# Query latent and query heads with the tokens stationary, latent norm by products of ones, two early conv tiles

## What was changed

The query latent and the query heads are computed with 64 token columns stationary and the weights streamed, in two halves of the partitions that are then turned (and, for the latent, added) by a product with an identity; ScalarE copies the rows in between. The latent's sum of squares is computed already spread, by a stationary block of ones, so that the root and the reciprocal are over 128x512 and the four spreading products go. On TensorE the second mod_tile of mod1 stands ahead of the query latent's sum of squares, and mod_sum(1) ahead of the turning of the heads. VectorE's add_tile(1, 3) and add_tile(1, 4) stand earlier. Two conv tiles instead of four are loaded ahead of the wait on the layer 0 dots, and each conv tile has a semaphore of its own.

```diff
 RELEASED_AT = {tile: n for n, tile in enumerate(RELEASED)}
 BESIDE = {"wq1": 1, "mod6": 1 + TPW}
-CIN_FIRST, CIN_EARLY = 2, 4
+CIN_FIRST, CIN_EARLY = 2, 2
 CIN_TILES = 3 * TPW
...
+        r_ckv = ckv_sq[:, 1, :]
...
-        r_ckv = sb("r_ckv", [P, KB])
+        fold_wide = sb("fold_wide", [P, QS])
...
+        hq_rows, q_rows = work[:, 0:Q_LORA], work[:, Q_LORA:2 * Q_LORA]
...
                 if k == CIN_EARLY:
                     e.wait_ge(S["dots"], NT - 3)
-                e.dma_start(big[:, k * TILE:(k + 1) * TILE], cin_t[k]).then_inc(S[f"cin_landed{k // TPW}"], 16)
+                e.dma_start(big[:, k * TILE:(k + 1) * TILE], cin_t[k]).then_inc(S[f"cin_landed{k}"], 16)
             stream("mod5")
             e.wait_ge(S["key_scores"], len(GROUP_AT[0]))
...
+            g.tensor_tensor(fold_wide[:], ident[:, 0:QS], ident[:, QS:2 * QS], ALU.add).then_inc(S["wide"], 1)
...
                 lo = c % strips * ROPE
                 ins = mm(PS[lo:lo + ROPE, 6, :], w1[:, c, P:P + ROPE], xa[:, c, :], start=c < strips, stop=c >= NC - strips)
             ins.then_inc(S["kr_strips"], 1)
+            e.wait_ge(S["ckv_sq"], KVC)
+            for m in range(KVC):
+                ins = mm(PS[:, 0, :], ones[:, 0:1].broadcast_to([P, P]), ckv_sq[:, m, :], start=m == 0, stop=m == KVC - 1)
+            ins.then_inc(S["ckv_ss"], 1)
+
             qx = slice(T, T + WIN)
-            for c in range(NC):
-                ins = mm(PS[:, 7, 2 * QS:3 * QS], w1[:, c, 0:P], xa[:, c, qx], start=c == 0, stop=c == NC - 1)
-            ins.then_inc(S["ring_used"], 2)
+
+            def hq_half_sums(w, lo, n):
+
+                for i in range(HC):
+                    for s in range(2):
+                        ins = mm(PS[s * QS:(s + 1) * QS, 1, lo:lo + n], xa[:, s * HC + i, qx], w[:, s * HC + i, 0:n],
+                                 start=i == 0, stop=i == HC - 1)
+                return ins
+
+            e.wait_ge(S["x_scaled"], 1)
+            hq_half_sums(w1, 2 * P, P).then_inc(S["ring_used"], 2)
             e.wait_ge(S["kr_parts"], 1)
             mm(PS[0:ROPE, 6, :], const("fold"), kr_parts, start=True, stop=True).then_inc(S["kr_out"], 1)
-            w = tile("q0", 0)[:].rearrange("p (c n) -> p c n", c=NC)
-            for m in range(2):
-                for c in range(NC):
-                    ins = mm(PS[:, 7, m * QS:(m + 1) * QS], w[:, c, m * P:(m + 1) * P], xa[:, c, qx], start=c == 0,
-                             stop=c == NC - 1)
+            hq_half_sums(tile("q0", 0)[:].rearrange("p (c n) -> p c n", c=NC), 0, 2 * P).then_inc(S["hq_sums"], 1)
+            mod_tile(1, 0)
+            e.wait_ge(S["hq_rows"], 1)
+            e.wait_ge(S["wide"], 3)
+            for m in range(QC):
+                ins = mm(PS[:, 7, m * QS:(m + 1) * QS], hq_rows[:, m * P:(m + 1) * P], fold_wide[:], start=True, stop=True)
             ins.then_inc(S["hq_out"], 1)
-            mod_tile(1, 0)
-
-            e.wait_ge(S["ckv_sq"], KVC)
-            for kc in range(KB):
-                for m in range(KVC):
-                    ins = mm(PS[:, 0, kc:kc + 1], ckv_sq[:, m, kc * P:(kc + 1) * P], ones[:, 0:1], start=m == 0,
-                             stop=m == KVC - 1)
-            ins.then_inc(S["ckv_ss"], 1)
+            mod_tile(1, 1)
             e.wait_ge(S["hq_sq"], 1)
-
-            e.wait_ge(S["x_scaled"], 1)
             for m in range(QC):
                 ins = mm(PS[0:QS, 1, 0:1], hq_sq[:, m, :], ones[:, 0:1], start=m == 0, stop=m == QC - 1)
             ins.then_inc(S["hq_ss"], 1)
-            mod_tile(1, 1)
-            e.wait_ge(S["ckv_r"], 1)
-            for kc in range(KB):
-                ins = mm(PS[:, 2, kc * P:(kc + 1) * P], r_ckv[:, kc:kc + 1].broadcast_to([P, P]), ident, start=True, stop=True)
-            ins.then_inc(S["ckv_spread"], 1)
-            e.wait_ge(S["hq_r"], 1)
-            mm(PS[:, 1, 0:QS], r_hq[0:QS, :].broadcast_to([QS, P]), ident[0:QS, 0:QS], start=True, stop=True)\
-                .then_inc(S["hq_spread"], 1)
-
+
+            e.wait_ge(S["ckv_rt"], 1)
             w = [tile("p", k)[:].rearrange("p (c n) -> p c n", c=NC) for k in range(2)]
             for c in range(NC):
                 for k in range(2):
                     ins = mm(PS[k * WIN:(k + 1) * WIN, 0, 0:CH], xa[:, c, qx], w[k][:, c, :], start=c == 0, stop=c == NC - 1)
             ins.then_inc(S["ring_used"], 3)
+            e.wait_ge(S["hq_r"], 1)
+            mm(PS[:, 1, 0:QS], r_hq[0:QS, :].broadcast_to([QS, P]), ident[0:QS, 0:QS], start=True, stop=True)\
+                .then_inc(S["hq_spread"], 1)
             e.wait_ge(S["kvb_landed"], 16)
             e.wait_ge(S["ckv_n"], 1)
...
             e.wait_ge(S["qb_landed"], 16)
             e.wait_ge(S["hq_n"], 1)
+            for c in range(QC):
+                for s in range(2):
+                    ins = mm(PS[s * QS:(s + 1) * QS, 1, 0:Q_LORA], hq[:, c, :], qbw[:, c, s * Q_LORA:(s + 1) * Q_LORA],
+                             start=c == 0, stop=c == QC - 1)
+            ins.then_inc(S["q_sums"], 1)
+            mod_sum(1)
+            e.wait_ge(S["q_turnable"], 1)
+
+            def turn_queries(out_, a, n):
+
+                s, a = divmod(a, Q_LORA)
+                return mm(out_, q_rows[:, a:a + n], ident[:, s * QS:(s + 1) * QS], start=True, stop=True)
+
             for j in range(PAIRS):
-                for c in range(QC):
-                    ins = mm(PS[:, 1, j * QS:(j + 1) * QS], qbw[:, c, j * P:(j + 1) * P], hq[:, c, :], start=c == 0, stop=c == QC - 1)
+                turn_queries(PS[:, 1, j * QS:(j + 1) * QS], j * P, P)
             for h in range(HEADS):
-                a = HEADS * NOPE + h * ROPE
-                for c in range(QC):
-                    ins = mm(PS[0:ROPE, 2, h * QS:(h + 1) * QS], qbw[:, c, a:a + ROPE], hq[:, c, :], start=c == 0, stop=c == QC - 1)
+                ins = turn_queries(PS[0:ROPE, 2, h * QS:(h + 1) * QS], HEADS * NOPE + h * ROPE, ROPE)
             ins.then_inc(S["q_out"], 1)
-            mod_sum(1)
             e.wait_ge(S["pooled"], 1)
             mm(PS[0:ROPE, 0, 0:T], rconst("rot"), kr[0:ROPE, T:KV], start=True, stop=True).then_inc(S["kr_rot"], 1)
...
             norm_spread(1, NT)
             e.wait_ge(S["xf"], 2)
             for which in range(3):
-                e.wait_ge(S[f"cin_landed{which}"], 16 * TPW)
                 for k in range(TPW):
+                    e.wait_ge(S[f"cin_landed{which * TPW + k}"], 16)
                     if which < 2:
                         ins = product(cin[:, which * TPW + k], k, 4 + which, xf, NT)
                     else:
...
                 act(ckv_sq[:, m, :], PS[:, 4 + m, :], ACT.Square).then_inc(S["ckv_sq"], 1)
             e.wait_ge(S["kr_strips"], 1)
             act(kr_parts, PS[:, 6, :], ACT.Copy).then_inc(S["kr_parts"], 1)
+            e.wait_ge(S["ckv_ss"], 1)
+            act(r_ckv, PS[:, 0, :], ACT.Sqrt, bias=eps[:], scale=1.0 / KV_LORA).then_inc(S["ckv_rt"], 1)
             e.wait_ge(S["kr_out"], 1)
             act(kr_sq[0:ROPE, :], PS[0:ROPE, 6, :], ACT.Square).then_inc(S["kr_sq"], 1)
+            e.wait_ge(S["hq_sums"], 1)
+            act(hq_rows, PS[:, 1, 0:Q_LORA], ACT.Copy).then_inc(S["hq_rows"], 1)
             e.wait_ge(S["hq_out"], 1)
             act(hq_sq, PS[:, 7, 0:QC * QS], ACT.Square).then_inc(S["hq_sq"], 1)
-            e.wait_ge(S["ckv_ss"], 1)
-            act(r_ckv[:], PS[:, 0, 0:KB], ACT.Sqrt, bias=eps[:], scale=1.0 / KV_LORA).then_inc(S["ckv_rt"], 1)
             e.wait_ge(S["hq_ss"], 1)
             act(r_hq[0:QS, :], PS[0:QS, 1, 0:1], ACT.Sqrt, bias=eps[0:QS, :], scale=1.0 / Q_LORA).then_inc(S["hq_rt"], 1)
             for j in range(PAIRS):
                 e.wait_ge(S["kn_out"], j + 1)
                 act(ksq[:, j, :], PS[:, 4 + j, :], ACT.Square).then_inc(S["kn_sq"], 1)
+            e.wait_ge(S["q_sums"], 1)
+            act(q_rows, PS[:, 1, 0:Q_LORA], ACT.Copy).then_inc(S["q_turnable"], 1)
             e.wait_ge(S["q_out"], 1)
             for k in range(2):
                 lo = k * 64
...
             for m in range(KVC):
                 e.wait_ge(S["ckv_sq"], m + 1)
                 ts(ckv[:, m, :], PS[:, 4 + m, :], const("kvag")[:, m:m + 1], None, ALU.mult).then_inc(S["ckv_copied"], 1)
+            e.wait_ge(S["ckv_rt"], 1)
+            ch(v_.reciprocal(r_ckv, r_ckv))
             e.wait_ge(S["rope_landed"], 16)
             e.wait_ge(S["kr_sq"], 1)
             ts(kr[0:ROPE, :], PS[0:ROPE, 6, :], rconst("kgr"), None, ALU.mult).then_inc(S["kr_copied"], 1)
+            e.wait_ge(S["ckv_copied"], KVC)
+            tt(ckv, ckv, r_ckv.unsqueeze(1).broadcast_to([P, KVC, KV]), ALU.mult).then_inc(S["ckv_n"], 1)
+            add_tile(1, 2)
             e.wait_ge(S["hq_sq"], 1)
             for m in range(QC):
                 ins = ts(hq[:, m, :], PS[:, 7, m * QS:(m + 1) * QS], const("qag")[:, m:m + 1], None, ALU.mult)
             ins.then_inc(S["hq_copied"], 1)
-            add_tile(1, 2)
-            e.wait_ge(S["ckv_rt"], 1)
```

(8 more changed lines are left out.)

## The program it belongs to

```python
def mla_queries(h_q, q_a_norm, q_b_w, q_norm):            # h_q: 384 wide
    q = (rmsnorm(h_q, q_a_norm) @ q_b_w).reshape(B, L, N_HEADS, QK_HEAD)   # 8 x (64 + 32)
    return rmsnorm(q, q_norm)

def mla_keys_values(h_kv, kv_a_norm, kv_b_w, k_norm):
    ckv, k_rope = h_kv[..., :KV_LORA], h_kv[..., KV_LORA:]                 # 256 and 32 wide
    kv = (rmsnorm(ckv, kv_a_norm) @ kv_b_w).reshape(B, L, N_HEADS, QK_NOPE + V_HEAD)
    ...

def even_mixer(xm, xmc, ...):
    h = xm @ w_in
    ...
    y = jnp.concatenate([attn, multiscale_pool(h_pool, pool_w, pool_scale)], axis=-1) @ w_out

def short_conv_mixer(xm, w_in, conv_w, w_out):            # w_in: 1024 x 3072, the "cin" tiles
    h = xm @ w_in
    ...

def peer_ffn(xm, wq, keys, u_tab, v_tab):
    ...
    u = jnp.take(u_tab, eid, axis=0)                      # 128 rows of each table for every token
    a = jax.nn.gelu(jnp.einsum('cd,ced->ce', xc, u), approximate=False)
    coef = (g * a.astype(jnp.float32)).astype(xc.dtype)
    return jnp.einsum('ce,ced->cd', coef, jnp.take(v_tab, eid, axis=0))
```

## The kernel as it stood

| what | value |
|---|---|
| median of 3 runs | 494.0 us |
| profiled execution, its own time / span of its slowest core | 494.4 us / 492.6 us |
| spans of the eight cores | 484.4 to 492.6 us |
| TensorE busy / VectorE busy | 386.0 us (78%) / 236.4 us (48%) |
| bytes moved, mean rate | 160.30 MB, 325 GB/s |
| chain of waits, share of the span | DMA 42%, TensorE 35%, issue 8%, VectorE 7% |
| latent products L601 on that chain | 42.53 to 60.07 us |
| latent sum of squares L626 on that chain | 2.22 us |
| one reciprocal of 128x512 on VectorE (L1142) | 3,354 ns |
| mod5 tiles' landing, last DMA of the conv stage on that chain | at 357.49 us |

### Its profile

The page is one execution under the profiler, slowest core; times in us unless marked ns, Lnnn a source line. Parts: engine busy times, 40 slices in busy tenths (PEclk is TensorE's granted clock), DMA queues, the critical chain, the costliest instruction groups (busy, mean ns, idle before and its releaser), DMA issues.

```text
span 492.6 us, 5110 instructions; the slowest of 8 cores (484.4 to 492.6 us)
## 1 busy us (share of the span) xinstructions
PE 386.0 (78%) x1898; PEld 150.0 (30%) x1898; DVE 236.4 (48%) x511; ACT 91.4 (19%) x239; POOL 71.4 (14%) x95
## 2 busy tenths in 40 slices
PE   3767999999999788678788987389769576776773
PEld 1203375724482321311111211123345222222220
DVE  0334125878777326376457643212328566533443
ACT  3200010134230220222112211200013022111111
POOL 4000000000000002133232330000100422322330
PEclk9955987886556776566765557569876755555555
DMA  8999999999999999999999999999999999999993
GB/s 234 339 345 343 336 349 344 329 343 349 331 278 284 305 347 341 341 339 339 345 322 336 342 330 334 345 339 341 321 343 342 269 320 347 345 330 341 345 341 124
DMA packets 23101, 160.30 MB, mean 325 GB/s; under 512 B 2564, under 2 KB 2948, under 8 KB 4260
## 3 DMA queue, kind: packets, MB, share of 16 engines
q1 hardware_dynamic: 13428, 90.76, 55.2%
q0 software_dynamic: 9648, 69.21, 41.6%
HBM read 159.83 MB, written 0.13 MB: 325 GB/s over the span
## 4 chain that ended last, share of the span: by engine, by line
DMA 42%; PE 35%; issue 8%; DVE 7%; SPq 3%; ACT 2%; another core or an unknown queue 1%; ACTq 0%; POOLq 0%; DVEq 0%
DMA ring<-uv,index 27%; DMA ring<-mod_t 13%; PE PS L845 5%; PE PS L556 4%; PE PS L601 4%; DVE ring L1385 3%; SPq L388 3%; DMA ring<-uv,halves 2%; PE PS L685 2%; PE PS L658 2%; PE PS L738 2%; PE PS L717 1%; PE PS L714 1%; PE PS L731 1%; PE PS L524 1%
## 5 line engine op out<-in xcount | busy, mean ns | idle before, releaser
L845 PE MATMUL PS<-ring,coef 128*32 128x256 f32 (+1 forms) x392 | 89.3, 725 | 61.1 <-ACT coef L1070 33.2
L1385 DVE CUSTOM_DVE_ANT_0 ring<-ring,PS 128x1024 f32<-128x1024 f32 x66 | 80.6, 1221 | 103.4 <-DMA ring<-uv,index 85.4
L497 POOL DMA_INDIRECT ring<-uv,index x65 | 61.5, 946 | 347.9 <-DVE index L1330 216.3
L1065 ACT ACTIVATE gelus<-dots 128x1 f32<-128x1 f32 x66 | 13.4, 203 | 174.4 <-DVE dots L1385 174.4
L845 PEld LDWEIGHTS PS<-ring,coef 128*32 128x32 f32 (+1 forms) x392 | 12.5, 137 | 104.4 <-ACT coef L1070 55.4
L832 PE MATMUL PS<-x_rows,pick_two 98*128 98x512 f32 x64 | 37.9, 694 | 0.0
L524 PE MATMUL PS<-ring,scol 128*32 128x512 f32 (+1 forms) x192 | 28.2, 709 | 10.9 <-DMA ring<-mod_t 10.9
L832 PE MATMUL PS<-x_rows,pick_row 98*128 98x512 f32 x68 | 34.9, 610 | 0.0
L832 PEld LDWEIGHTS PS<-x_rows,pick_row 98*128 98x128 f32 x68 | 14.8, 270 | 44.1 <-issue 35.6
L556 PE MATMUL PS<-big,xf 128*34 128x512 f32 (+1 forms) x128 | 22.5, 570 | 1.5 <-DVE xf L1302 1.5
L832 PEld LDWEIGHTS PS<-x_rows,pick_two 98*128 98x128 f32 x64 | 15.8, 305 | 24.6 <-issue 24.5
(11 more groups left out here) (255 smaller groups left out, 450.3 us busy)
## 6 DMA issues: line engine op xcount, KB each, us to landing
ring<-mod_t SPq DMA_DIRECT2D x37, 1024.0 KB, 19.0
big<-cin_t SPq DMA_DIRECT2D x12, 1024.0 KB, 19.9
big<-mod_t SPq DMA_DIRECT2D x11, 1024.0 KB, 19.6
ring<-wout_t SPq DMA_DIRECT2D x4, 1024.0 KB, 9.7
ring<-wq_t SPq DMA_DIRECT2D x4, 1024.0 KB, 8.0
ring<-cout_t SPq DMA_DIRECT2D x4, 1024.0 KB, 33.5
big<-wq_t SPq DMA_DIRECT2D x4, 1024.0 KB, 31.3
ring<-win_t SPq DMA_DIRECT2D x3, 1024.0 KB, 33.1
```

The costliest lines, as they stand in the source:

```text
L497: g.indirect_dma_start(ring[slot][:], None, uv[layer], bass.IndirectOffsetOnAxis(ap=index[:, group, col:col + 1], axis=0))\
L845: ins = mm(PS[rows_ * h:rows_ * h + count, 2, 0:cols], band[:, NT - 1 - col:NT - 1 - col + count], ring[TOKEN_AT[n][0]][:, D + h * cols:D ...
L1065: ch(act(gelus[:, n:n + 1], dots[:, n:n + 1], ACT.Gelu))
L1385: v_.tensor_tensor_reduce(out=first, in0=first, in1=PS[:, b:b + 2, :].rearrange("p b t -> p (b t)"), scale=1.0, scalar=0.0, op0=ALU.mult, ...
```

## Forecast, written ahead of the run

TensorE bounds the latent stage, transfers everything from the first gather on. Of 5 to 6 us saved on TensorE, 3.2 us were taken to reach the end, conv tiles near zero: 490.8 us, range 487.2 to 494.6 us.

## Measured

Slower: a run takes 0.61% more time than it did.

The changed kernel took 496.12 us (median of 6 runs, 495.43 to 497.98), the kernel before 493.72 us beside it (6 runs, 492.67 to 495.65). The ratio is 1.0061, with a 95% interval of 1.0039 to 1.0083: slower by 0.6%, some 3 us by the ratio (the medians are 2.4 us apart). The profiled execution took 495.69 us, its slowest core (core 7) 493.9 us.

The account below looks back on a forecast made before the run.

Parts of the forecast that it names:

- The new latent stage saves 5 to 6 us on TensorE: Latent stage, TensorE: 15.0 us of products removed, 9.4 us come back, so the stage is 5 to 6 us shorter.
- Beside the transfers, which are nearly full, 3.2 us of it reach the end: Transfers, 102 to 178 us: filling 324 and 304 GB/s to 341 gives 2.3 + 3.1 us, idle time 1.3; 3.2 taken.
- VectorE's reciprocal over 128x512 ends well before the keys need the latent: Latent stage, VectorE: a reciprocal over 128x512 is added but ends well before the keys need the latent; no size given.
- The two conv tiles that move behind the gathers: Gathers and conv stage: gathers end sooner, conv loads take longer by the same time; near zero in the sum.
- a fixed price for each conv tile behind the gathers: Later rival, layer 0 gathers: no special stretch, each conv tile moved behind costs its own 3 us; no chance given.
- The strongest way to the other side: Gathers: moved conv tiles not paid back, mod5 lands 6 us later, 497 us; slower by over 0.3% had chance 0.11.
- The rival that the shorter latent stage does the harm by itself: Later rival, layer 0: gathers start beside mod4 tiles, take half their transfers, delay the dots; no chance given.

## Review

### Why the prediction was wrong

The main cause of the slowdown is the load of only two conv tiles ahead of the layer 0 gathers instead of four. With the four tiles put back and the rest of the change kept, the kernel took 497.52 us where the kernel before took 501.24 us (ratio 0.9931); with the two tiles alone put into the kernel before it took 508.59 us (ratio 1.0123). Those two ratios multiply to 1.0053, and the whole change, on another chip, has 1.0061. The conv tiles are the 1 MB tiles of the convolution's weights; mod4 are the modulation tiles that TensorE must sum before VectorE's first dot with gathered rows.

*The new latent stage saves 5 to 6 us on TensorE (15.0 us out, 9.4 us back).* Nearly so in its terms. The query latent's products took 3.47 us (3.6 forecast), the heads' products 2.59 us in the timeline (2.7), and the three groups of turning 0.96 + 2.40 us (3.1). But it is smaller on the path: the median over the cores of the start of the output projection went from 146.7 to 144.2 us, 2.5 us, of the first gather from 190.2 to 187.3 us. The 5.65 us between the slowest cores of the two traces (149.80 and 144.15 us) compare a core 1 with a core 7. And where TensorE is early, it meets transfers that are not: on the earliest core before, VectorE had to sum the last mod3 tiles first, waited for their landing, and TensorE then stood for 5.42 us for its copy. The Trainium skill, "TensorEngine Tiling (Array Packing)", section "When to Use Tiling", names this form for a streamed side of at most 64 columns: swap the two sides and tile the columns twice. This case's trace agrees: eight products of 256 streamed columns in two tiles took 2.26 us, where the sixteen of 64 streamed tokens that they replace took 4.42 us.

*Beside the transfers, which are nearly full, 3.2 us of it reach the end, as their slack between 102 and 178 us fills.* The size held for the latent part: with four tiles kept it gave 0.69% (0.46 to 0.92%), which is 3.4 us of 493.7 us. The way to it is shown only in part, and that the two sizes meet may be luck. The rates of 324 and 304 GB/s that the term started from are those of core 1; the mean of the eight cores was 336 GB/s from 102 to 149 us and 322 GB/s from 149 to 178 us, and with the change 340 and 337 GB/s. By 180 us this had brought 0.4 MB more, 1.3 us at 340 GB/s. Where the rest of the 3.4 us comes from no run shows. The range for the whole kernel rested on this term.

*VectorE's reciprocal over 128x512 ends well before the keys need the latent.* It held: it took 3.35 us from 64.70 us on, the scaled latent was ready at 69.96 us, and the keys' products began at 77.10 us.

*The two conv tiles that move behind the gathers make the gathers end sooner and the conv stage's loads longer by the same time, near zero in the sum.* This is the step that failed. It took the transfers as full from the first gather on. They are full only as long as something is queued, and at the start of layer 0's gathers the kernel has a pause: five slots for gathers, two of them on half of the cores still held by mod4 tiles, and no dot before all of mod4 has landed, been multiplied and been turned. On the slowest core of the changed kernel, core 7, the sixth gather was issued 20.1 us after the first. The pause was there before, hardly shorter (a median of 16.1 us over the cores, and 16.7 us with the change), but two more conv tiles stood queued in it. The nearest pair is core 6 of the kernel before, with 20.6 us: from 190 to 220 us it ran at 343, 329 and 329 GB/s, and core 7 of the changed kernel at 310, 240 and 283 GB/s. Over the eight cores a core was 0.4 MB ahead at 180 us and 1.0 MB behind by 230 us. The gathers did end sooner, but too little: the late conv tiles were issued at 291.9 instead of 297.3 us (medians over the cores), 5.4 us, where two tiles of 1.05 MB at 340 GB/s are 6.2 us alone and the latent stage's gain should have come on top. With 2, 3, 4 and 6 tiles queued the changed kernel took 1.0061, 0.9999, 0.9931 and 0.9942 of the time before: the pause takes about four tiles and no more. (Each is a ratio to the kernel before on the same chip: 1.0061 on one, 0.9931 on a second, 0.9999 and 0.9942 on a third.) So it was not a fixed price for each conv tile behind the gathers either: by that the step from four to six would have given another 1.3%.

*The strongest way to the other side was 497 us, by tiles that are not paid back by earlier gathers.* This is nearly the measured time, and the right part of the kernel, but with 6 us lost outright and no reason in the rows for it. The rows for it were at hand in the trace of before: on its core 1 the sixth gather was issued 15.9 us after the first. In 15.9 us at 340 GB/s 5.4 MB flow, and five gathers are 5.2 MB, so nearly nothing was left to spare, and any longer pause lives on the mod4 and conv tiles still queued. Its core 6 had such a pause, 20.6 us, and at the 20.1 us of core 7 of the changed kernel it is 6.8 MB, an estimate of 1.6 MB to come from them, with 2.1 MB less in the queue.

The rival that the shorter latent stage does the harm by itself fell as a cause of the loss, though its mechanism is seen. The mod4 tiles did not come earlier by as much as the gathers: their last product ended at a median of 193.7 us instead of 195.6 us, 1.9 us against 2.9 us. With four tiles kept, the last mod4 product ended after 200 us on six of the eight cores, and the kernel was still faster than the one before. With the two conv tiles put behind mod4 instead of ahead of its last three tiles, that last product ended at 188 to 193 us, and the ratio was 0.9973 instead of 1.0061. The Trainium skill, "DMA: Bandwidth & Descriptors", section "Queues, rings and completion order", says that each DMA engine takes turns between the queues that have work for it. The trace of the changed kernel fits: on core 7 the last mod4 tile had been issued by 166.6 us and was still on its way at 195.8 us, 8 us after the first gather's issue; the turns themselves no run here shows.

Three things are open: whether two tiles behind mod4 really gain less than four ahead of it (0.9973 and 0.9931, with intervals that overlap), as both had moved the same bytes by 290 us; how most of the latent stage's 3.4 us reaches the end; and what the mod4 tiles' late landing costs by itself, as the kernel that loads them first also moves the two conv tiles to where the transfers ran dry.

### What to carry to other kernels

A transfer that "only changes places" in a kernel bound by transfers is free only if something else is queued where it stood. Look for the pauses of the other queue (slots that wait for a consumer, a consumer that waits for a late operand), and count the bytes that are queued through them; here two tiles of 1 MB less cost 1.2 to 1.3%, more than a stage rewritten to be some 5 us shorter brought (0.7%). When a change has two parts that meet at the same resource, cost each by itself, and compare the bytes moved by a given time, and the length of a pause, over all cores, not on two different slowest cores.

### What the runs showed of the hardware

The granted clock differs between cores in the same stage, and with it the time of the same instructions. In the kernel before, 102 to 136 us had a granted clock of 0.63 on core 1 and 0.75 on core 6, and from 136 to 149 us 0.50 and 0.73; of 2.4 GHz, 0.50 is the lower level (1.2 GHz). The same eight products of the pooling (L760) took 1.86 us on core 1 and 1.21 us on core 6, and core 6 began its output projection at 136.24 us, 13.6 us ahead of core 1; how much of that lead is the clock's no run separates. Its first gather came only 7.2 us earlier (186.10 and 193.26 us). Part of the lead went where VectorE waited for mod3 tiles, core 6 of the kernel before:

```profile
136.24 9.74 PE L556 MATMUL PS<-ring,mix 128*34 128x512 f32 x32 [0.96 <-DVE mix L1271]
139.23 2.35 DVE L1172 SCALAR_TENSOR_TENSOR ring<-ring,scol 128x2048 f32<-128x2048 f32 x1 [3.12 <-DMA ring<-mod_t]
142.76 2.35 DVE L1172 SCALAR_TENSOR_TENSOR ring<-ring,scol 128x2048 f32<-128x2048 f32 x1 [1.18 <-DMA ring<-mod_t]
...
151.39 1.12 PE L569 MATMUL PS<-pack,y_rows 128*128 128x128 f32 x4 [5.42 <-DVE y_rows L1279]
```

The sums of mod3 (L1172) stand ahead of VectorE's copy of the projected rows, and TensorE idles 5.42 us for that copy.
